# A causal mask moved from TensorE to GpSimd, transposes spread over eight turns, and a bank of sums that is copied out before it is divided

### What is the reference?

```python
s = (jnp.einsum('bhqd,bhsd->bhqs', qc, kf) * scale
     + cq[..., :, None] - cum[..., None, :])
s = jnp.where(k_pos[None, :] <= q_pos[:, None], s, NEG_INF)
p = jax.nn.softmax(s, axis=-1)
return jnp.einsum('bhqs,bhsd->bhqd', p, vf).astype(q.dtype)
```

### Which lines change?

The mask matmuls are gone; GpSimd sets the upper triangle of P's diagonal blocks to zero after the exponential, two blocks in one instruction where the spacing allows it, and TensorE waits for that before it multiplies P with V. P and V are multiplied four turns after the scores instead of three, with six tiles P instead of five. The eight transposes of a group are split over two turns. VectorE copies bank 6 raw into one of two buffers, and divides from there; TensorE waits for the copy alone. The products of w_out with the gate go from GpSimd to VectorE, spread over two heads, and two of the first three loads of w_up are issued at the start of the loop, the third at its end.

```diff
-    tribias_b = sb(CA.take(256), 128, BF16)
...
-    NPT = 5
-    pt = [sb(B3.take(2048), 1024, BF16) for _ in range(NPT - 1)]
-    pt.append(sb(t2_o + 3 * 4096, 1024, BF16))
+    NPT = 6
+    pt = [sb(B3.take(2048), 1024, BF16) for _ in range(4)]
+    pt += [sb(t2_o + 8192 + 2048 * q_, 1024, BF16) for q_ in range(2)]
...
+    o_raw = [sb(t2_o + 12288 + 1040 * q_, 260, F32).rearrange("p (q d) -> p q d", q=4) for q_ in range(2)]
...
-    LOOK = 3
+    LOOK = 4
...
-            TJ[SLOTS * hg + (3, 5, 8, 13)[grp]] = (hg + 1, grp)
+            for q_ in range(2):
+                TJ[SLOTS * hg + ((0, 1), (2, 7), (10, 11), (12, 15))[grp][q_]] = (hg + 1, grp, q_)
...
+    DIAG = []
+    for n in range(NSL):
+        offs = []
+        for b_ in range(2):
+            o_ = b_ * 512
+            for (c, j) in HEAD_BANKS[2 * (n % SLOTS) + b_]:
+                if j >= 4 * c:
+                    offs.append(o_)
+                o_ += min(512, 512 * (c + 1) - 128 * j)
+        DIAG.append([])
+        while offs:
+            a_ = offs.pop(0)
+            b_ = offs[0] if offs and 2 * offs[0] - a_ <= 1024 else None
+            if b_ is not None:
+                offs.pop(0)
+            DIAG[n].append((a_, b_))
+    MASKED = list(itertools.accumulate(len(d) for d in DIAG))
+    WOUT_AT = {SLOTS * h_ + q_: p_ for p_, (h_, q_) in enumerate(itertools.product((11, 12), (1, 6, 10, 16)))}
...
     def pool_program(e):
...
-        for p_ in range(8):
-            e.wait_ge(wout_in[p_ % 2], 16 * (p_ // 2 + 1))
-            if p_ == 0:
-                e.wait_ge(pv_ps, 8 * SLOTS)
-                e.wait_ge(mod_sb, 12)
-            e.tensor_tensor(out=woutb[:, p_, :], in0=stage[p_ % 2], in1=gtb[:, 0:1024], op=ALU.mult).then_inc(wout_sb, 1)
-        for m in range(3):
-            e.dma_start(out=wupb[m], in_=wup_v[:, m]).then_inc(wup_in[m], 16)
+        for n in range(NSL):
+            if n == 4:
+                for m in range(2):
+                    e.dma_start(out=wupb[m], in_=wup_v[:, m]).then_inc(wup_in[m], 16)
+            if DIAG[n]:
+                e.wait_ge(p_sb, n + 1)
+            for (a_, b_) in DIAG[n]:
+                if b_ is None:
+                    select(pt[n % NPT][:, a_:a_ + 128], ALU.is_ge, 0.0, 1, -1).then_inc(msk_sb, 1)
+                else:
+                    two = pt[n % NPT][:, a_:2 * b_ - a_].rearrange("p (b c) -> p b c", b=2)[:, :, 0:128]
+                    e.affine_select(out=two, in_=two, pattern=[[0, 2], [1, 128]], compare_op=ALU.is_ge, fill=0.0, base=0,
+                                    channel_multiplier=-1).then_inc(msk_sb, 1)
+        e.wait_ge(pv_ps, NSL)
+        e.dma_start(out=wupb[2], in_=wup_v[:, 2]).then_inc(wup_in[2], 16)
...
     def pe_program(e):
...
                         last = mm(bank[:, o_:o_ + N], kT[0:W, j * 128:(j + 1) * 128], qT[0:W, q0:q0 + N],
-                                  True, not diag)
-                        if diag:
-                            last = mm(bank[:, o_:o_ + 128], ident_b, tribias_b, False, True)
+                                  True, True)
...
-                e.wait_ge(qk_sb, t_before[n])
-                qk_transposes(*TJ[n])
+                hg, grp, q_ = TJ[n]
+                if q_ == 0:
+                    e.wait_ge(qk_sb, 4 * hg + grp)
+                qk_transposes(hg, grp, 4 * q_, 4 * q_ + 4)
...
                 e.wait_ge(p_sb, m + 1)
+                if DIAG[m]:
+                    e.wait_ge(msk_sb, MASKED[m])
...
     def dve_program(e):
...
                 if k >= 2:
-                    e.wait_ge(o_sb, k - 1)
-                e.reciprocal(out=rden[k % 2], in_=ob[:, :, 64]).then_inc(den_sb, 1)
+                    e.wait_ge(on_sb, k - 1)
+                raw = o_raw[k % 2]
+                e.tensor_copy(out=raw, in_=ob).then_inc(o_sb, 1)
+                e.wait_ge(o_sb, k + 1)
+                e.reciprocal(out=rden[k % 2], in_=raw[:, :, 64]).then_inc(den_sb, 1)
...
-                tt(oN[p_ % 2][:, 4 * c:4 * c + 4, (hg % 2) * 64:(hg % 2) * 64 + 64], ob[:, :, 0:64],
-                   rden[k % 2].unsqueeze(2).to_broadcast([128, 4, 64]), ALU.mult).then_inc(o_sb, 1)
-            if n in TJ:
-                qk_evict(*TJ[n])
+                tt(oN[p_ % 2][:, 4 * c:4 * c + 4, (hg % 2) * 64:(hg % 2) * 64 + 64], raw[:, :, 0:64],
+                   rden[k % 2].unsqueeze(2).to_broadcast([128, 4, 64]), ALU.mult).then_inc(on_sb, 1)
+            if n in TJ and TJ[n][2] == 1:
+                qk_evict(TJ[n][0], TJ[n][1])
+            if n in WOUT_AT:
+                p_ = WOUT_AT[n]
+                e.wait_ge(wout_in[p_ % 2], 16 * (p_ // 2 + 1))
+                if p_ == 0:
+                    e.wait_ge(pv_ps, 8 * SLOTS)
+                    e.wait_ge(mod_sb, 12)
+                tt(woutb[:, p_, :], stage[p_ % 2], gtb[:, 0:1024], ALU.mult).then_inc(wout_sb, 1)
```

More of the change, by code:

```diff
@@ L1 @@
+import itertools
 import numpy as np
@@ L287, in build_program @@
         for grp in range(4):
-            TJ[SLOTS * hg + (3, 5, 8, 13)[grp]] = (hg + 1, grp)
+            for q_ in range(2):
+                TJ[SLOTS * hg + ((0, 1), (2, 7), (10, 11), (12, 15))[grp][q_]] = (hg + 1, grp, q_)
     TURNS = max(TJ) + 1
-    t_before = {n: sum(1 for n_ in TJ if n_ < n) + 4 for n in TJ}
+    DIAG = []
[16 more added lines that the diff above has]
+    WOUT_AT = {SLOTS * h_ + q_: p_ for p_, (h_, q_) in enumerate(itertools.product((11, 12), (1, 6, 10, 16)))}
     def span(c, j):
@@ L371, in build_program @@
     qk_ps, qk_sb = S("qk_ps"), S("qk_sb")
-    s_ps, p_sb, pv_ps = S("s_ps"), S("p_sb"), S("pv_ps")
-    den_sb, o_sb = S("den_sb"), S("o_sb")
+    s_ps, p_sb, msk_sb, pv_ps = S("s_ps"), S("p_sb"), S("msk_sb"), S("pv_ps")
+    o_sb, den_sb, on_sb = S("o_sb"), S("den_sb"), S("on_sb")
     oT_in = [[S(f"oT_in{q_}{c}") for c in range(4)] for q_ in range(2)]
@@ L411, in sync_program @@
             for c in range(4):
-                e.wait_ge(o_sb, 4 * (2 * pr + 1) + c + 1)
+                e.wait_ge(on_sb, 4 * (2 * pr + 1) + c + 1)
                 e.dma_start_transpose(out=oT[:, pr, c * 512:(c + 1) * 512].rearrange("p (i t) -> p i t", i=4),
@@ L435, in pool_program @@
         e.memset(tri_f, 1.0).then_inc(k_pool, 1)
-        e.memset(res1, 0.0).then_inc(k_pool, 1)
         e.wait_ge(k_pool, 1)
@@ L440, in pool_program @@
         select(tri_f, ALU.is_ge, 0.0, 1, -1).then_inc(k_pool, 1)
[L441 to L444, removed]
+        e.wait_ge(k_pool, 4)
         e.tensor_copy(out=ident_b, in_=ident_f).then_inc(k_pool, 1)
@@ L593, in ada, with qk_transposes @@
             return last
-        def qk_transposes(hg, grp):
+        def qk_transposes(hg, grp, lo, hi):
             QS, KS, VS, W, h = head_cfg(hg)
             src = QS if grp // 2 == 0 else KS
-            if hg == 8 and grp == 0:
+            if hg == 8 and grp == 0 and lo == 0:
                 e.wait_ge(gain_sb, 32)
@@ L603, in qk_transposes @@
                 e.wait_ge(cum_sb, 27)
-            for s_ in range(8):
+            for s_ in range(lo, hi):
                 last = e.transpose(out=pbank_bf(7)[0:W, s_ * 128:(s_ + 1) * 128],
                                    in_=src[:, (grp % 2) * 8 + s_, h, 0:W], identity=ident_b)
-            last.then_inc(qk_ps, 1)
-        e.wait_ge(k_pool, 15)
+            if hi == 8:
+                last.then_inc(qk_ps, 1)
+        e.wait_ge(k_pool, 12)
         e.wait_ge(k_dve, 2)
@@ L683, in pe_program @@
                     e.wait_ge(qk_sb, grp)
-                qk_transposes(0, grp)
+                qk_transposes(0, grp, 0, 8)
             elif it[0] == "G1":
@@ L726, in pe_program @@
                         q0, N = span(c, j)
-                        diag = j >= 4 * c
                         last = mm(bank[:, o_:o_ + N], kT[0:W, j * 128:(j + 1) * 128], qT[0:W, q0:q0 + N],
-                                  True, not diag)
-                        if diag:
-                            last = mm(bank[:, o_:o_ + 128], ident_b, tribias_b, False, True)
+                                  True, True)
                         o_ += N
```

### Where does the old version spend its time?

The page is one execution under the profiler, slowest core; times in us unless marked ns, Lnnn a source line. Parts: engine busy times, 40 slices in busy tenths (PEclk is TensorE's granted clock), DMA queues, the critical chain, the costliest instruction groups (busy, mean ns, idle before and its releaser), DMA issues.

```text
span 1098.1 us, 21686 instructions; the slowest of 8 cores (1087.8 to 1098.1 us)
## 1 busy us (share of the span) xinstructions
PE 1014.7 (92%) x7648; PEld 546.4 (50%) x7648; DVE 622.2 (57%) x952; ACT 577.1 (53%) x778; POOL 243.4 (22%) x288
## 2 busy tenths in 40 slices
PE   0489999989899999999899979999999999999998
PEld 0445555434567666666544534444444444444443
DVE  1457434677453323323143549995698649875985
ACT  3367343444799999999636544440244204421430
POOL 1124456523000000340000013431133202320330
PEclk9899999999899999999689989999999999999999
DMA  8955437302011110477500013421043203320315
GB/s 239 289 149 151 78 70 125 67 12 39 1 22 22 21 16 17 108 168 161 154 2 1 1 43 93 96 39 20 21 115 58 39 1 77 78 39 1 77 72 235
DMA packets 34936, 82.74 MB, mean 75 GB/s; under 512 B 19472, under 2 KB 19472, under 8 KB 32400
## 3 DMA queue, kind: packets, MB, share of 16 engines
q1 hardware_dynamic: 29504, 55.13, 16.8%
q0 software_dynamic: 5328, 26.23, 14.7%
HBM read 94.99 MB, written 8.39 MB: 94 GB/s over the span
## 4 chain that ended last, share of the span: by engine, by line
PE 78%; DVE 9%; issue 5%; DMA 4%; ACT 3%; SPq 0%; DVEq 0%; ACTq 0%
PE psum L582 66%; PE psum L751 7%; DVE arena L1184 4%; DMA arena<-w_ada 4%; DVE arena L938 3%; PE psum L605 2%; PE psum L626 1%; PE psum L790 1%; ACT arena L914 1%; ACT arena L838 1%; DVE arena L1143 1%; ACT arena L865 1%; DVE arena L1015 0%; PE psum L693 0%; ACT arena L897 0%
## 5 line engine op out<-in xcount | busy, mean ns | idle before, releaser
L582 PE MATMUL psum<-arena 128*128 128x512 bf16 (+9 forms) x4640 | 904.3, 345 | 63.4 <-DVE arena L987 41.4
L582 PEld LDWEIGHTS psum<-arena 128*128 128x128 bf16 (+3 forms) x4640 | 391.7, 99 | 468.1 <-issue 95.5
L897 ACT ACTIVATE arena<-psum 128x1024 bf16<-128x1024 f32 x272 | 252.8, 1082 | 11.2 <-PE psum L582 10.2
L1184 DVE SCALAR_TENSOR_TENSOR arena<-psum,arena 128x1023 f32<-128x1023 f32 (+1 forms) x176 | 224.5, 1280 | 44.5 <-ACT arena L930 34.1
L938 DVE TENSOR_TENSOR arena<-psum,arena 128x1024 f32<-128x1024 f32 (+7 forms) x253 | 174.0, 703 | 128.1 <-PE psum L582 111.3
L576 POOL TENSOR_TENSOR arena<-arena 128x1024 bf16<-128x1024 f32 x44 | 107.9, 2452 | 466.7 <-ACT arena L900 256.2
L930 ACT ACTIVATE arena<-psum,arena 128x1024 f32<-128x1024 f32 x88 | 105.7, 1201 | 78.5 <-PE psum L582 60.7
L751 PEld LDWEIGHTS psum<-arena 128*128 128x128 bf16 x2176 | 100.0, 100 | 52.7 <-issue 19.2
L751 PE MATMUL psum<-arena 128*128 128x65 bf16 x2176 | 113.9, 196 | 7.4 <-DVE arena L938 6.1
L929 ACT ACTIVATE arena<-psum 128x2 f32<-128x2 f32 x44 | 7.5, 171 | 190.6 <-PE psum L582 185.4
L1143 DVE RECIPROCAL arena<-psum 128x4 f32<-128x4 f32 x64 | 11.7, 182 | 150.7 <-PE psum L751 150.6
(11 more groups left out here) (88 smaller groups left out, 388.5 us busy)
## 6 DMA issues: line engine op xcount, KB each, us to landing
arena<-x SPq DMA_DIRECT2D x32, 512.0 KB, 15.0
arena<-w_up POOLq DMA_DIRECT2D x22, 512.0 KB, 5.2
arena<-w_down SPq DMA_DIRECT2D x22, 512.0 KB, 3.7
arena<-w_ada SPq DMA_DIRECT2D x4, 2048.0 KB, 31.4
arena<-w_ada POOLq DMA_DIRECT2D x8, 1024.0 KB, 9.9
out<-arena SPq DMA_DIRECT2D x16, 512.0 KB, 2.7
arena<-w_in POOLq DMA_DIRECT2D x6, 1024.0 KB, 11.1
arena<-w_out SPq DMA_DIRECT2D x8, 512.0 KB, 4.1
```

What stands on the lines that cost most here:

```text
L582: return e.matmul(out, lhsT=lhsT, rhs=rhs, start=start, stop=stop)
L897: e.activation(out=pt[n % NPT], in_=psum[:, ((n + 2) % 3) * 1024:((n + 2) % 3) * 1024 + 1024], func=AF.Exp).then_inc(p_sb, 1)
L1184: return e.scalar_tensor_tensor(out=cbuf[:, c_lo:c_hi], in0=src, scalar=cw[:, q_, ch:ch + 1], in1=cbuf[:, c_lo:c_hi], op0=ALU.mult, op1=AL ...
```

### How fast was the old version?

| what | before |
|---|---|
| time, median of 3 (lowest to highest) | 1099.3 us (1099.28 to 1102.51) |
| the profiled execution: time, span of its slowest core (6) | 1099.7 us, 1098.1 us |
| spans of the 8 cores | 1087.8 to 1098.1 us |
| busy PE, DVE, ACT, POOL on core 6 | 1014.7, 622.2, 577.1, 243.4 us |
| exponentials (L897), first and last start | 281.6 us, 544.6 us |
| matmuls of P and V (L751) | 2176, 113.9 us busy |
| reciprocals of the sums (L1143) | 64, mean 182 ns |

### What happened to the run time?

New time over old: 1.0088, so slower.

The changed kernel takes 1109.5 us (median of 6 runs, 1108.6 to 1110.5), the kernel before 1101.2 us in the runs beside it: the ratio is 1.0088, 95% interval 1.0073 to 1.0103. The change made the kernel slower by 0.9%. In some executions, whatever the kernel, part of the cores ran at a lower clock and the time was longer; ratios leave the longest of these out, and loops are compared on core 0 of the profiles.

A forecast was written before the change was run, and what follows sets the result against it. The prediction took ScalarE's exponential to set the pace of the attention loop, with its idle time as the most to regain. Its terms, 3 + 1 + 1.5 - 0.5 = 5 us, gave 1094.3 us, between 1087 and 1103.

The forecast's parts named there:

- cuts the transposes into halves, which smooths TensorE: Attention loop: splitting the transposes evens TensorE's work, helping give back ScalarE's idle time, of which 3 us was taken.
- ScalarE sets the pace: Attention loop: the exponential on ScalarE is the limit, busy 24.96 of 25 us mid-loop, about 0.9 us a slot.
- The gain that was forecast for the loop: Attention loop: 3 us of ScalarE's idle time come back, and 1 us more at the start of the loop.
- ScalarE's idle time, 4.7 us: Between 275 and 500 us: ScalarE's wait for TensorE, 4.7 us, held to be the most the change can give back.
- The raw copy frees the bank sooner: Attention loop: bank of sums free after one copy, not reciprocal and multiply; TensorE's wait for it was 4.5 us.
- half a microsecond was counted: Last chain: VectorE's added copies and w_out products cost 0.5 us, and nothing elsewhere in the loop.
- the strongest case named against the forecast: Loop: emptier TensorE gets half clock a head earlier, 17 slots, 5 us; with late masks about 1104 us; slower has 0.21.
- the 1.5 us that the prediction counted: End of the loop at half clock: TensorE sets the pace, fewer columns save about 0.1 us in some 16 slots.
- Late masks: Attention loop: GpSimd's masks coming late, part of the slower case of about 1104 us; look-ahead gives each about a slot.

### Why was the prediction wrong?

The prediction was 1094.3 us, faster by 5 us; the kernel took 1109.5 us, 0.9% longer than before.

**The main cause is the new place of the transposes, which made TensorE wait until VectorE had copied out its own earlier transposes.** The change starts the second and the fourth group of transposes (turns 2 and 12 of a head) in the turn directly after the end of the group before them. All groups use one PSUM bank, VectorE needs 0.69 us to copy it out, and TensorE, which does its work in order, stood still with the next scores behind it. Twice in each head the next exponential came 1.38 us after the one before instead of 0.90. With these two half groups moved by one turn (to turns 3 and 13), and all else as changed, both distances were 0.90 us again, the loop of exponentials on one core fell from 267.0 to 252.0 us (256.9 us before the change), and the kernel took 1093.3 us, 0.4% less than the kernel before.

**The step that failed was "cuts the transposes into halves, which smooths TensorE".** It counted how the work is spread and not which bank each half needs and when that bank is free, and so put at nothing what cost 15.0 us in the loop. Two delays of 0.48 us in 15 heads make 14 us of that. The wait that the profile records for TensorE is less, 10.0 us; it is counted from the ends of matmul records, and these can overlap what follows (in the changed kernel's timeline one of products with V, 403.84 to 404.25 us, ends 0.17 us after the next scores begin).

**"ScalarE sets the pace" was nearly right for the kernel before and did not hold after.** Before, it was busy 98.5 of 100 us; in the changed kernel 95.3, with TensorE at 86.4, so the pace was set by waits and by neither engine. The gain that was forecast for the loop, 4 us in its middle and at its start, is real: 4.9 us with the two half groups moved (252.0 us against 256.9). With whole groups put into the turns that open a new chunk it is 7.0 us (249.9 us), with ScalarE busy 100.0 of 100 us. The prediction held ScalarE's idle time, 4.7 us, to be the most that could come back; that was too low, because the loop before was 12.2 us longer than 271 distances of 0.903 us. The wait for the transposes hid this gain. What of it belongs to the masks, what to the deeper look-ahead and what to the copy was not tried apart.

**The raw copy frees the bank sooner, as said, but the wait did not shrink: it grew from 4.5 to 18.5 us.** The transposes of the kernel before lay in just those turns and filled the time of the division; the prediction did not see that they were moved away. This wait cost little, an estimated 2 us (the difference between 252.0 us, where it is 18.6 us, and 249.9 us, where it is gone), since it was still covered. Without the copy, with the division taken from the bank of sums (1161.5 us), the next exponential came 0.34 us later at each chunk and a head took 1.4 us more, so the copy is needed once the filling is gone.

**The end of the loop was mis-sized: half a microsecond was counted, 3.7 us came.** The third load of w_up is issued 1 us ahead of the last transposing transfer, whose first packet then started 3.6 us after its issue instead of 1.2; TensorE's wait for it went from 3.6 to 6.8 us. Issuing the load after the first tile of the output projection brought 3.3 us back. The last mask, which TensorE awaits for 1.3 us at the end of the loop, was not counted either.

**The clock went the other way than in the strongest case named against the forecast.** That case had TensorE, emptier, fall to half clock a head earlier and on more cores. In the changed kernel all cores kept the full clock to 540 us, while two of before had fallen in the last head. That gave the slowest core some 6 us back and hid part of the loss: on an undisturbed core the kernel is 14.3 us longer, not 8. Why the clock held was not tested. So the 1.5 us that the prediction counted for fewer columns at half clock in the last head had no place to come, and no run shows them. Late masks were no cause either; in the middle of the loop (290 to 525 us) TensorE's list of waits has none for them.

With whole groups and the later load the kernel took 1089.5 us, 0.9% less than before: the masks, the copy and the deeper look-ahead stayed, and nearly the whole loss was in where two things had been put.

### What carries over to other kernels?

When work is spread over more turns, write down for each piece which buffer it needs and when the piece before it leaves that buffer; an in-order engine passes a short wait on to everything behind it. Look at what fills a wait before moving the filling away, and count a wait only where the engine that it feeds runs dry: here 18.5 us of recorded waiting cost about 2 us, and 10 us cost 15. The distance between the starts of an engine's instructions shows such a loss even where the engine is recorded as busy. A load that is issued at the end of a stage meets the stage's last transfers.

### What did the runs show of the hardware?

The record of an exponential says little about its cost: it is 1.02 us long at the median in the changed kernel and 1.44 us with whole groups of transposes, while back to back the exponentials start 0.903 us apart in both. The Trainium skill, in Perfetto Trace Analysis, section Optimizing Scalar/DVE Operations, says that profiled latency is longer than the time for which the engine is busy, because a part of it overlaps with the next instruction; the trace agrees so far as records of 1.02 us follow each other at 0.903 us. Why they grow to 1.44 us is open.

GpSimd's mask of one 128 x 128 block takes 0.29 us by itself, and the same beside VectorE's copies of transposes out of PSUM (11 cases on core 0). Beside the division from the raw copy, a product of VectorE with both operands in SBUF, it takes 0.47 us at the median (24 cases, 0.29 to 0.58 us), and 1.6 us beside one of the products of w_out (2 cases). The Trainium skill, GPSIMD Engine Reference, section Specifications, has GpSimd and VectorE share their SBUF interfaces, with contention for VectorE's instructions with two SBUF inputs: these records agree. The division from PSUM before the change had only one operand in SBUF.

In the kernel that left out the raw copy (1161.5 us) the granted clock fell to 1.2 GHz for parts of the loop, on every core (0.80 on average from 325 to 350 us on core 0), and the loop grew by 40 us where the waits alone explain 22. Its idle stretches in front of the products with V were 0.62 us long (29.6 us in 48 places), in the changed kernel, which kept its clock there, 0.34 us (18.5 us in 55). That the longer stretches brought the clock down is not shown.
